# A hybrid decoder layer on eight cores: attention masks moved behind the other VectorE work of their unit, and attended rows loaded in two pieces

### What is the reference?

```python
proj = h @ w_in                                     # 1024 -> 2304
qa, ka, va, qb, kb, vb = split(proj)
oa = rms_norm(mixer_a(qa, ka, va, sinks_a), norm_a_g)   # 8 heads, window 128, per-head sinks, ALiBi
ob = rms_norm(mixer_b(qb, kb, vb), norm_b_g)            # 8 heads, patterns (128,1), (512,4), (2048,16)
mix = concatenate([oa, ob], -1) @ w_o
h = layer_norm(ALPHA * h + mix, ln1_g, ln1_b)
u = causal_dwconv(h @ w_up, conv_w, conv_b)         # 3 taps, 2 * 2816 channels
ff = (gelu(u[..., :2816]) * u[..., 2816:]) @ w_down
h = layer_norm(ALPHA * h + ff, ln2_g, ln2_b)
# banded attention: softmax of q k / 8 - slope * distance within the band;
# mixer B merges its three patterns by their softmax denominators
```

### What does the change do?

The "M" entry of a unit stood directly behind its "S"; now it stands behind everything else of the unit ("V", "E", "L", "U", "Q"), which moves the masks on VectorE alone. The rows of tile 0 of pairs 0 to 6 (`at[:, 0:7, :]`, 896 KB) are loaded by SyncE at unit 7 of the last pair, followed by the four loads of x that stood at unit 12; pair 7 (128 KB) is loaded when its rows are stored, with a semaphore of its own, on which only the last square waits. The first two loads of W_up stand directly behind it. The squares stand one unit later, and the sum of squares and all that follows it two units later.

```diff
 FIRST_ROWS = [(LAST_PAIR + at, kind, i) for at, kind, i in
-              [(24 + i // 2, "sq", i) for i in range(4)] + [(26, "rms", 0)] + [(28 + i, "wo", i) for i in range(8)] +
-              [(30 + 2 * s, "ln1a", s) for s in range(4)] + [(31 + 2 * s, "ln1b", s) for s in range(4)] +
-              [(34 + 2 * s, "hb", s) for s in range(4)] + [(36 + 2 * s, "tr", s) for s in range(4)]]
+              [(25 + i // 2, "sq", i) for i in range(4)] + [(28, "rms", 0)] + [(30 + i, "wo", i) for i in range(8)] +
+              [(32 + 2 * s, "ln1a", s) for s in range(4)] + [(33 + 2 * s, "ln1b", s) for s in range(4)] +
+              [(36 + 2 * s, "hb", s) for s in range(4)] + [(38 + 2 * s, "tr", s) for s in range(4)]]
@@ attention_order
         if u < len(UNITS):
             seq.append(("S", u))
-            seq.append(("M", u))
         while state["v"] <= min(u - lag, len(UNITS) - 1):
...
             if a_after[u] == n:
                 step(u)
+                seq.append(("M", u))
...
         step(u)
         seq.extend(("Q", k) for k in range(NQ) if Q_AFTER[k] == u)
+        if u < len(UNITS):
+            seq.append(("M", u))
         seq.extend((kind, i) for at, kind, i in FIRST_ROWS if at == u)
@@ ScalarE, square
                     act.wait_ge(qk_mm, NQ)
+                    if i == 3:
+                        act.wait_ge(at7_in, 16)
@@ SyncE, load_at
                 if t > 0:
                     sp.wait_ge(wo_mm, 8 * t)
-                else:
-                    sp.wait_ge(score_mm, LAST_PAIR)
-                    sp.wait_ge(qk_mm, NQ)
@@ SyncE, the walk over SEQ
-                elif kind == "S" and i == LAST_PAIR + 12:
+                elif kind == "S" and i == LAST_PAIR + 7:
                     sp.wait_ge(score_mm, LAST_PAIR)
                     sp.wait_ge(mask_done, LAST_PAIR)
+                    sp.wait_ge(qk_mm, NQ)
+                    for k in range(4):
+                        sp.wait_ge(oT_out[k], 16 * ((stored - 1 - k) // 4 + 1))
+                    sp.dma_start(out=at[:, 0:7, :], in_=accT_v[:, 0:7, 0:TT]).then_inc(at_in, 16)
                     for s in range(NSUB):
                         load_x(0, s)
-                elif kind == "S" and i == LAST_PAIR + 20:
-                    sp.wait_ge(wup_cast, 16 * 11)
-                    sp.wait_ge(pv_mm, LAST_PAIR + 12)
-                    for k in range(2):
-                        load_wu(k)
...
                     sp.dma_start(out=accT_d[p][:, t * TT:(t + 1) * TT], in_=oT[n % 4][:]).then_inc(oT_out[n % 4], 16)
+                    stored = n + 1
                     if (p, t) == (7, 0):
                         for k in range(4):
                             sp.wait_ge(oT_out[k], 16 * ((n - k) // 4 + 1))
-                        load_at(0)
+                        sp.dma_start(out=at[:, 7, :], in_=accT_v[:, 7, 0:TT]).then_inc(at7_in, 16)
+                        sp.wait_ge(wup_cast, 16 * 11)
+                        sp.wait_ge(pv_mm, LAST_PAIR + 12)
+                        for k in range(2):
+                            load_wu(k)
```

More of the change, by code:

```diff
@@ L377, in build_nc @@
         at_in = sem("at_in")
+        at7_in = sem("at7_in")
         x_in = [sem(f"x_in{s}") for s in range(NSUB)]
```

### What does the profiler show before the change?

How to read it: one execution, slowest core, us unless ns; L and a number is a source line. 1 busy time by engine, 2 the same in 40 slices (tenths; PEclk the granted TensorE clock), 3 DMA queues, 4 the chain that set the end, 5 groups by cost and what they waited for, 6 DMA issues and landing times.

```text
span 1875.6 us, 33293 instructions; the slowest of 8 cores (1858.7 to 1875.6 us)
## 1 busy us (share of the span) xinstructions
PE 1660.8 (89%) x11056; PEld 802.3 (43%) x11056; DVE 1242.5 (66%) x1973; ACT 807.2 (43%) x1063; POOL 595.1 (32%) x663
## 2 busy tenths in 40 slices
PE   3799998989999568999889999989889879999997
PEld 1344444545555334444344444444434334344443
DVE  0244444656566476957976985994994995896794
ACT  0355555566667545433343352351441442433350
POOL 1000000000001152536445444453452552553634
PEclk9899997989997789999999999999999999999999
DMA  9487955767774407914322331430530531421321
GB/s 146 84 148 132 148 156 144 169 160 169 179 170 136 158 9 186 238 66 135 130 96 99 131 131 53 172 135 23 191 124 35 191 113 46 168 102 68 131 94 46
DMA packets 100088, 235.05 MB, mean 125 GB/s; under 512 B 22352, under 2 KB 70608, under 8 KB 84432
## 3 DMA queue, kind: packets, MB, share of 16 engines
q1 hardware_dynamic: 72432, 199.37, 32.5%
q0 software_dynamic: 27488, 33.56, 12.8%
HBM read 228.70 MB, written 49.28 MB: 148 GB/s over the span
## 4 chain that ended last, share of the span: by engine, by line
PE 58%; DVE 18%; issue 13%; ACT 4%; DMA 3%; POOL 2%; DVEq 1%; another core or an unknown queue 1%; ACTq 0%; SPq 0%; POOLq 0%
PE pall L664 16%; PE pall L649 15%; PE pall L616 6%; PE pall L550 5%; PE pall L585 5%; PE pall L565 4%; PE pall L518 3%; DVE sb_ys L918 3%; DVE sb_ys L928 3%; DVE sb_ys L915 2%; ACT sb_pt L718 2%; DVE sb_ys L925 2%; PE pall L545 2%; DVE sb_xr L801 2%; DMA sb_w_in_bf<-w_in 2%
## 5 line engine op out<-in xcount | busy, mean ns | idle before, releaser
L649 PE MATMUL pall<-sb_hT,sb_wu 128*128 128x512 bf16 x2816 | 647.2, 388 | 58.6 <-DVE sb_ys L928 51.8
L776 ACT ACTIVATE sb_ys<-pall,sb_cst 128x512 f32<-128x512 f32 x352 | 254.4, 773 | 486.4 <-PE pall L649 464.9
L649 PEld LDWEIGHTS pall<-sb_hT,sb_wu 128*128 128x128 bf16 x2816 | 277.2, 100 | 408.9 <-issue 101.5
L718 ACT ACTIVATE sb_pt<-pall 128x1024 bf16<-128x1024 f32 (+1 forms) x236 | 237.1, 1015 | 183.9 <-PE pall L585 181.8
L664 PE MATMUL pall<-sb_wd,sb_gT 128*128 128x512 bf16 x1408 | 305.2, 379 | 0.0
L1039 POOL TENSOR_TENSOR sb_gT<-sb_ys 128x512 bf16<-128x512 f32 x176 | 192.3, 1093 | 222.4 <-ACT sb_ys L756 152.3
L973 POOL TENSOR_TENSOR sb_xr<-sb_xr,sb_gb 128x1024 f32<-128x1024 f32 x64 | 151.0, 2359 | 200.3 <-DVE sb_xr L816 200.3
L869 DVE TENSOR_TENSOR sb_pt<-sb_pt,sb_tabB 128x1024 bf16<-128x1024 bf16 (+1 forms) x172 | 121.6, 707 | 136.3 <-ACT sb_pt L718 136.2
L664 PEld LDWEIGHTS pall<-sb_wd,sb_gT 128*128 128x128 bf16 x1408 | 137.5, 98 | 164.5
L756 ACT ACTIVATE sb_ys<-sb_ys 128x512 f32<-128x512 f32 x176 | 110.6, 628 | 191.9 <-DVE sb_ys L925 191.8
L938 DVE SCALAR_TENSOR_TENSOR sb_xr<-sb_xr,pall 128x512 f32<-128x512 f32 x64 | 41.2, 683 | 191.6 <-PE pall L664 191.6
(11 more groups left out here) (75 smaller groups left out, 1638.4 us busy)
## 6 DMA issues: line engine op xcount, KB each, us to landing
sb_wu<-wup_d SPq DMA_DIRECT2D x88, 1024.0 KB, 5.3
sb_xb<-x_d SPq DMA_DIRECT2D x24, 1024.0 KB, 6.8
sb_xr<-x SPq DMA_DIRECT2D x32, 512.0 KB, 7.1
y<-sb_xr SPq DMA_DIRECT2D x31, 512.0 KB, 2.9
wup_d<-w_up POOLq DMA_DIRECT2D x11, 1024.0 KB, 19.2
sb_xb<-xT POOLq DMA_DIRECT2D x8, 1024.0 KB, 18.4
x_d<-sb_xb SPq DMA_DIRECT2D x8, 1024.0 KB, 7.1
accT_d<-sb_oT SPq DMA_DIRECT2D x64, 128.0 KB, 4.7
```

The source lines that it names most:

```text
L649: mm = pe.matmul(pall[:, pair_banks(u)[half], :], lhsT=wu[k % NWU][:, kc, off + half * 128:off + half * 128 + 128], rhs=hT[t % 2][:, kc, : ...
L718: act.activation(out=pt[i % NPT][:, :, lo:512], in_=pall[:, SLOT_BANK[("S", i)]:SLOT_BANK[("S", i)] + 2, lo:512], func=AF.Exp, scale=0.125 ...
L776: act.activation(out=ys[n % NY][:, half, 0:TT], in_=pall[:, pair_banks(PAIRS_T * t + i)[half], :], func=AF.Identity, scale=col(C_CW + cc * ...
```

### How fast was the old version?

| what | value |
|---|---|
| time, median of 3 runs | 1879.65 us (1878.13 to 1882.82) |
| profiled execution | 1877.13 us, span of its slowest core (core 6) 1875.6 us |
| spans of the eight cores | 1858.7 to 1875.6 us |
| PE busy | 1660.8 us (89%) |
| DVE busy | 1242.5 us (66%) |
| ACT busy | 807.2 us (43%) |
| POOL busy | 595.1 us (32%) |
| mean granted TensorE clock, core 6 | 0.955 |

### Faster or slower?

The edit saved 1.4% of the run time.

The changed kernel takes 1847.43 us (median of 4 runs), against 1879.11 us for the kernel before on the same chip: ratio 0.9855, 95% interval 0.9825 to 0.9885. The medians are 31.7 us apart; the ratio amounts to some 27 us. The forecast was 1869 us, range 1860 to 1878.

What follows compares the result with a forecast made beforehand. It took TensorE as nearly always busy in the three dilated pair stages, waiting mostly for VectorE. Masks 7 us plus earlier sum of squares 4.5 us, about 11 us, off 1879.65 gave 1869 us, range 1860 to 1878.

Steps and rivals of the forecast that it cites:

- The masks are worth 7 us, a third of 21.1 us of waits: Dilated pair stages: four TensorE waits each lose a mask and part of an exponential, about a third: 7 of 21.1 us.
- The four kinds of waits on VectorE's evacuations: TensorE's waits in the dilated pair stages: copies into acc 7.5 us, osum 5.0, bqk evacuations 4.5, oT 4.1; 21.1 in all.
- Little is given back by later masks: Dilated pair stages: pair-B masks are wanted two units later, mask waits are only 1.9 us, so little is given back.
- The forecast's way to end slower: Some 170 masks behind evacuations each 0.05 us or more late, crowded queue takes the second gain: 1886 us; slower 0.09.
- SyncE comes late, so the early load stands in front of the store; the sum of squares comes 4.5 us earlier: Before the sum of squares: early 0.9 MB load delays pair 7's store about 4 us; sum still 4 to 5 us earlier.
- The two units moved ahead fill idle time: Before the sum of squares: the two attention units moved ahead of it fill idle time; no size given.

### Why was the prediction wrong: direction right, the main term four times too small?

**The main cause.** The kernel became about 1.5% faster (1879.11 to 1847.43 us, ratio 0.9855) because VectorE, which works its list in order, now takes finished results out of PSUM, for which TensorE stands, before it waits for the newest exponential and does the mask of that unit. With the moved masks alone, and the rows loaded as before, the kernel took 1845.43 us against 1876.06, ratio 0.984 (0.9817 to 0.9863): the ratio of the whole change within the intervals, with not one instruction changed but in its place. TensorE's waits for VectorE's evacuations in pairs 4 to 6, 21.1 us on core 6 before, fell to 1.7 us in the changed kernel. When, with the masks moved, TensorE was made to wait for the mask of the next unit at the eight places of each pair where it waits for a pattern-16 copy, the time rose to 1865.17 us, and pairs 4 to 6 took 291.6 us on the median core: 272.2 without that wait, 292.7 in the kernel before. So holding TensorE to the newest masks costs this much even with VectorE in its new order. It is not a measure of what the old order cost at these copies, since at five of the eight places the run asks for a later mask than the copy stood behind before, and 13.8 of the 19.8 us of waits for masks on core 3 stand there. The Trainium skill, TensorE: Matmul & The Clock Gate, section Architectural detail, calls the queues of ScalarE and VectorE strict FIFO. The trace agrees: VectorE was idle for 1.57 us in front of a mask while a product whose inputs were ready lay behind it.

**"The masks are worth 7 us, a third of 21.1 us of waits": the step that failed.** The waits named were the right ones, and the term was mis-sized. With the masks moved alone, the median core gained 6.2 us in mixer A (228.7 to 222.5 us), 20.5 us in pairs 4 to 6 and 2.4 us from unit 41 of pair 6, near the end of that pair, to the sum of squares, 29 us in all. Three things were missed.

1. *What lies in front of the wanted operation.* The estimate took a third off each wait, for one mask of 0.69 us and part of an exponential. In the wait of 2.72 us of TensorE that was looked at, the idle time of VectorE for the exponential (1.57 us) and the mask make up 2.26 us. VectorE's waits for the exponential came to 87.0 us in 82 waits between 286 and 550 us on core 6 before, and 14.6 us in 34 after. It is not idle for less: its waits for TensorE's projections of queries and keys rose from 18.0 to 73.8 us, but no finished work that TensorE wants lies behind those for long, and TensorE's own waits for that evacuation are 0.3 us. The four kinds of waits on VectorE's evacuations, 21.1 us on core 6, fell to 1.7 us and not to 14. Part of it was handed on: waits for masks rose by 4.5 us, and 4.2 us of waits for ScalarE's copies appeared. TensorE's idle time in pairs 4 to 6 fell from 25.1 to 13.0 us on that core.
2. *The granted clock.* The same matmuls of these pairs took 267.57 us before and 261.46 us after on core 6, with granted clocks of 0.90, 0.95 and 0.98 in the three pairs before and 0.96, 0.98 and 0.98 after; on the median core the time at 1.2 instead of 2.4 GHz fell from 34 to 14 us. The low clock lay in the first 30 us of each pair (on core 6 within 288 to 315, 397 to 410 and 503 to 506 us), where eight copies follow twelve units and TensorE stopped for up to 2.7 us. With the waits on masks added to the moved masks, 24 places in the three pairs, the time at 1.2 GHz on the median core was 31 us, as against 12 us without them, and core 1 was busy for 268.12 instead of 260.16 us on as many matmuls. So the gain in these pairs was about one and a half times the idle time that went (18.2 us for 12.1 us on core 6), and the added waits cost as much more than their length (22.1 us for 14.2 us on core 1). The Trainium skill, TensorE: Matmul & The Clock Gate, section A second HAM failure mode, tells of a kernel whose frequent micro-idles between groups of matmuls made the clock oscillate. The trace agrees: with no wait for a mask above 1.5 us the granted clock went between 0.5 and 1.0, at a mean of 0.95.
3. *Mixer A was left out.* The estimate looked at the waits from 286 us on. In the stage before, the eight tiles became 0.8 us shorter each, 6 us in all. There the oT product stood behind the mask of its unit: on core 6 TensorE waited for it 10 times, 2.6 us in all, and not once after, its idle time in the stage fell from 7.4 to 2.9 us and the stage from 228.6 to 225.1 us. The rest of the median core's 6 us is not taken apart.

**"Little is given back by later masks": right.** TensorE's waits for them rose from 1.9 to 6.4 us, which the gain outweighs by far. The forecast's way to end slower, some 170 masks each 0.05 us too late and more, comes to 8.5 us or 1888 us (it said 1886); 4.5 us of it came.

**"The gain sits at the pair starts" was not said, and should have been.** With only the pattern-16 masks moved, 12 of 43 units, pairs 4 to 6 took 277.7 us: three quarters of the gain. The waits on the acc copies pointed there, since these twelve units close eight groups and each group is followed by a copy.

**"SyncE comes late, so the early load stands in front of the store; the sum of squares comes 4.5 us earlier": the mechanism was right, and the sum came out in part by errors that cancel.** The early load was issued 0.4 us behind the last W_o row, as forecast. The store took 10.15 us instead of 7.95 on core 6, 2.2 us more where 4 were taken, and the load behind it 3.05 us instead of 9.36. With the masks left and only the rows changed, the sum of squares came 5.0 us earlier (68.2 to 63.2 us behind unit 41 of pair 6). But the split load, with the loads of x and W_up that move with it, brought it 6.8 us forward (68.9 to 62.0 us, one chip), more than was taken, and the two units that now stand in front of it, which the sum had at nothing, put it 3.1 us back (65.8 to 68.9 us, across two chips).

**"The two units moved ahead fill idle time": half right, and not in the sum.** They shorten the stretch from the sum of squares to the MLP from 62.9 to 57.9 us, to within 0.1 us in every kernel that has the shift. Less the 3.1 us in front of the sum of squares, the shift by itself nets 1.7 us. With the masks left as before and only the rows and the shift changed, two runs gave a median core of 1857.6 and 1861.9 us against 1865.6, 4 to 8 us less, and a slowest core of 1866.14 and 1871.25 us against 1876.06.

**What stays open.** How much of the rows and the shift reaches the slowest core, which sets the time, when the masks are moved too. The masks alone gave ratio 0.984 on one chip and the whole change 0.9855 in the runs of the result, with overlapping intervals; on one chip, two runs of the whole change lay 6 to 7 us below the same kernel without the split load (9 us on the median core), too few for an interval. How the gain in pairs 4 to 6 divides among the kinds of waits is known only so far that three quarters come from the pattern-16 masks. In the profiled execution of the changed kernel the slowest core, 5, spent 4.6 us of pairs 4 to 6 waiting for x, where core 6 spent 1.4 us and core 3 none, and took 283 us for them where the median core took 274.

### What carries over to other kernels?

In an engine's list, put what another engine is already waiting for ahead of what depends on the newest input; the test is whether the engine sits idle at the head of its list while work with finished inputs lies behind it, and the row to look for is the wait of the evacuating engine for the newest input (87 us here), not only that of TensorE. Its idle time as a whole says little: here it only moved to waits behind which nothing urgent lay. Do not take the listed waits of TensorE as the ceiling of such a change: read the granted clock of the stretch beside them, and look at every stage that runs the same list. When a load behind a late store is split, check also what stands in the queue in front of the store.

### What did the runs show of the hardware?

Stops well below a microsecond went ahead of a fall of TensorE's clock here, and longer ones did not always bring one. With the masks moved and waits added, core 3 stood at a granted clock of 0.5 from 386.2 to 393.1 us, behind a stop of 0.68 us at 384.4 us; behind stops of 1.43, 1.16 and 1.22 us at 410, 415 and 421 us the granted clock was 1.00 up to 430 us. Over pairs 4 to 6 of core 1, 24.7 us of idle time in 292.8 went with a granted clock of 0.95, and 10.5 us in 270.7 with 0.98. Eight 128x512 matmuls took 3.59 us at the lower of the two levels and 1.90 us at the higher.
